# Expert loop of a token-mixing and expert layer: the down product of two blocks ago moved ahead of the turns

## The edit

In each step of the expert loop, TensorE does the down product of block n - 2 right after the up product of block n, and the turns of the activations of block n - 1 and of the tokens of block n + 2 come behind it. Behind the loop, the down product of the last block but one also goes ahead of the last turn. No other engine's program is changed.

```diff
@@ -2114,15 +2114,15 @@
                 up(n, par)
                 if isinstance(n, int) and n == 0:
                     turn_x(1, 1)
+                if known(n, 2):
+                    down(n - 2, par)
                 if known(n, 1):
                     turn_hid(n - 1, 1 - par)
                 if more:
                     turn_x(n + 2, par)
-                if known(n, 2):
-                    down(n - 2, par)
             second, last = over_blocks(pe, body)
+            down(second, 1)
             turn_hid(last, 0)
-            down(second, 1)
             down(last, 0)
```

## The program it belongs to

```python
def expert_block(args):
    tok, e = args
    xb = h_pad[tok]                                             # 128 x 1024
    hid = jax.nn.silu(xb @ w_gate[e]) * (xb @ w_up[e])          # 128 x 256
    return hid @ w_down[e]                                      # 128 x 1024

yb = lax.map(expert_block, (row_tok.reshape(n_blocks, MOE_BLOCK), block_e))
yb = yb.reshape(rows, d) * row_w[:, None].astype(yb.dtype)
return jax.ops.segment_sum(yb, row_tok, num_segments=t + 1)[:t]
```

## Where the time went without the edit

| | before |
|---|---|
| time, median of 3 runs | 1499.94 us (1496.29 to 1503.13) |
| the profiled execution | 1504.11 us, span 1502.4 us |
| PE busy | 1276.4 us (85%) |
| PEld busy | 1084.6 us (72%) |
| DVE busy | 1127.2 us (75%) |
| ACT busy | 876.2 us (58%) |
| POOL busy | 790.2 us (53%) |
| DMA | 334.94 MB, mean 223 GB/s |

### One profiled run, no edit

The page is one execution under the profiler, slowest core; times in us unless marked ns, Lnnn a source line. Parts: engine busy times, 40 slices in busy tenths (PEclk is TensorE's granted clock), DMA queues, the critical chain, the costliest instruction groups (busy, mean ns, idle before and its releaser), DMA issues. The chain is left out here.

```text
span 1502.4 us, 24141 instructions
## 1 busy us (share of the span) xinstructions
PE 1276.4 (85%) x6387; PEld 1084.6 (72%) x6387; DVE 1127.2 (75%) x1442; ACT 876.2 (58%) x1043; POOL 790.2 (53%) x643
## 2 busy tenths in 40 slices
PE   4787889986699879859999999999999999999920
PEld 3787888983588767647878787787878778787810
DVE  6925658744679976458979888897979888898818
ACT  7521201205535353248878778887878778887735
POOL 1127865804501335025767677676768667776720
PEclk9898989997799989969999999999999999999975
DMA  9232415256423245146999999999998999999647
GB/s 278 106 107 40 85 29 89 62 42 237 156 99 113 85 158 184 70 170 223 320 336 329 356 315 343 336 330 341 323 331 317 354 326 342 330 324 351 159 139 282
DMA packets 114164, 334.94 MB, mean 223 GB/s; under 512 B 30736, under 2 KB 61456, under 8 KB 89536
## 3 DMA queue, kind: packets, MB, share of 16 engines
q1 hardware_dynamic: 88928, 280.51, 52.4%
q0 software_dynamic: 24752, 53.73, 14.5%
q10 hardware_dynamic: 432, 0.07, 0.0%
HBM read 289.29 MB, written 71.14 MB: 240 GB/s over the span
## 5 line engine op out<-in xcount | busy, mean ns | idle before, releaser
L2142 DVE TENSOR_TENSOR moe_up_l<-rt_raw_up,moe_up_h 128x2048 fp32r<-128x2048 f32 x154 | 352.5, 2291 | 106.4 <-ACT moe_up_h L1959 106.1
L1959 ACT ACTIVATE moe_up_h<-rt_raw_up 128x2048 fp32r x154 | 294.2, 1912 | 119.3 <-DMA rt_raw_up<-in_w_up_dram 82.9
L2050 POOL DMA_INDIRECT acc<-moe_y,moe_idx_s x77 | 242.5, 3150 | 65.5 <-POOL moe_idx_s L2047 42.7
L2081 PE MATMUL moe_p_gu<-moe_up_h,moe_x_h 128*128 128x512 f32 x616 | 245.3, 398 | 2.5 <-DVE moe_x_l L2151 2.0
L2081 PE MATMUL moe_p_gu<-moe_up_l,moe_x_h 128*128 128x512 f32 x616 | 244.8, 397 | 0.0
L2081 PE MATMUL moe_p_gu<-moe_up_h,moe_x_l 128*128 128x512 f32 x616 | 244.5, 397 | 0.0
L2041 POOL DMA_INDIRECT moe_xg<-tok,moe_idx_g x79 | 175.2, 2218 | 63.6 <-POOL moe_idx_g L2038 61.8
L2163 DVE TENSOR_TENSOR moe_dn_l<-rt_raw_dn,moe_dn_h 128x2048 fp32r<-128x2048 f32 x77 | 175.9, 2285 | 5.9 <-ACT moe_dn_h L2005 5.8
L2093 PE MATMUL moe_p_dn<-moe_dn_h,moe_hid_h 128*128 128x512 f32 x308 | 132.1, 429 | 35.6 <-DVE moe_dn_l L2163 34.3
L2047 POOL COPY moe_idx_s<-keep_small 128x1 int32 (+1 forms) x77 | 103.1, 1339 | 110.2 <-ACT moe_y L1982 110.2
L2005 ACT ACTIVATE moe_dn_h<-rt_raw_dn 128x2048 fp32r x77 | 147.8, 1920 | 19.2 <-issue 8.6
(11 more groups left out here) (425 smaller groups left out, 2706.8 us busy)
## 6 DMA issues: line engine op xcount, KB each, us to landing
rt_raw_up<-in_w_gate_dram SPq DMA_DIRECT2D x64, 1024.0 KB, 9.5
rt_raw_up<-in_w_up_dram SPq DMA_DIRECT2D x64, 1024.0 KB, 12.9
rt_raw_dn<-in_w_down_dram SPq DMA_DIRECT2D x64, 1024.0 KB, 7.9
acc<-proj_ax SPq DMA_DIRECT2D x18, 512.0 KB, 2.6
final_x<-acc SPq DMA_DIRECT2D x18, 512.0 KB, 12.4
co_win<-in_w_in_dram SPq DMA_DIRECT2D x16, 512.0 KB, 4.9
resid<-trunk_x SPq DMA_DIRECT2D x9, 512.0 KB
proj_res<-resid SPq DMA_DIRECT2D x9, 512.0 KB, 3.3
```

Source lines behind the costliest of these rows:

```text
L1959: act.activation(up_h[:, par, half, :, :], raw_up[:, bass.ds(slot, 1), half, :, :].rearrange("p a k n -> p (a k) n"), ACT.Copy).then_inc(u ...
L2050: pool.indirect_dma_start(out=io.acc[par], in_=y[:, par, :], in_offset=None, out_offset=bass.IndirectOffsetOnAxis(ap=idx_s[:, par:par + 1] ...
L2081: mm = pe.matmul(p_gu[:, par, :].rearrange("p (a n) -> p a n", a=2), x, w, start=(i == 0), stop=(i == len(terms) - 1))
L2142: low = tt(up_l[:, par, half, :, :], raw_up[:, bass.ds(slot, 1), half, :, :].rearrange("p a k n -> p (a k) n"), up_h[:, par, half, :, :].b ...
```

## Measured

The edit cost 26.2% of the run time.

The kernel after takes 1896.08 us (median of 4 runs, 1891.22 to 1901.36) against 1501.54 us for the kernel before beside it: a ratio of 1.2622, 95% interval 1.259 to 1.2654, some 395 us slower. From the first to the last copy of a down product pass 755.0 us before and 1140.1 us after, so nearly all of it lies in the expert loop.

A forecast was written before the change was run, and what follows sets the result against it. The prediction took a loop of down product, turns, ScalarE and VectorE, about 12.0 us a step, to bound the expert loop. It summed 1500 + 146 (loop) + 30 (clock) to about 1676 us, range 1637 to 1745.

The forecast's parts named there:

- The loop's length: Expert loop, down product through turns to moe_dn_l and the next down product: 11.8 us a step, about 12.0 with hand-over.
- The count of 10.05 us for a step before: Expert loop before the change: 74 down products lie 10.05 us apart on average, TensorE nearly always having work.
- the loop's term: Expert loop: 1.95 us more in each of some 75 steps, 146 us in all.
- 1.15 us taken off the chain as a wait for weights: First turn to end of moe_dn_l: 10.11 us, 1.15 us of it a wait for weights, leaving 8.96 us of work.
- the clock, 30 us allowed: TensorE's matmuls slowed after a wait: 30 us, as if a quarter of the steps lost 1.6 us.
- The prediction's way to no loss: Expert loop: matrix copies run ahead of the turns, TensorE still sets the step; near 1498 us; same 0.03, faster 0.03.

## Review

### Why the prediction was right in the loop and wrong in the size

**The main cause.** The change closes a loop of one step: the down product holds back the turns; ScalarE and VectorE, in program order, do the turned data first and the down matrix's halves last; and the next down product needs those halves. With the down matrix's halves moved to the start of ScalarE's and VectorE's step, and TensorE's changed order kept, the kernel took 1495.12 us in place of 1896.08 us. A step grew from 9.93 us to 15.00 us, and 76 times 5.07 us is 385 of the 395 us. The prediction named this loop and its direction.

**The loop's length: right, for a loop without its two extras.** It was counted as 11.8 to 12.0 us a step, 146 us in all, from the down product (2.82 us) and the chain from the first turn to moe_dn_l (8.96 us). With TensorE kept running by filling matmuls and ScalarE's register loads out of the way, a step was 11.85 us, of which 2.88 us for the down product and 8.84 us for the chain in the step read, and the kernel 149 us slower than before. The count of 10.05 us for a step before is slightly off: its quotient is 10.07, and the copies of the down products lie 9.93 us apart; with 9.93 us the loop's term would have been 155 us.

**The step that failed first: 1.15 us taken off the chain as a wait for weights.** In the trace before, ScalarE was idle for 1.15 us before the first half of the up matrix, and the row named a weight DMA as its end. The prediction believed the name, and subtracted it. After the change DMA had room (a share of 0.65 against 0.94 between 700 and 1400 us), and the gap was still there, 1.30 us a step on average. It is ScalarE loading three register values, which begins beside the copies of the turned tokens and outlasts them; the trace before shows three loads of 0.28 us there. With these loads moved to where ScalarE waits anyway the gap was 0.0 us. In the loop it is paid every step: with TensorE kept running by matmuls without use, the kernel with the loads in place took 1758.31 us and the one with early loads 1653.33 us, 105 us apart. The two also differ in the number of these matmuls, 14 against 9, each fitted to the wait; but the chain from the first turn to the end of moe_dn_l shortened by as much, from 10.11 us in a step of the one to 8.84 us in a step of the other, and 76 times 1.27 us is 97 us.

**The term that was mis-sized: the clock, 30 us allowed, 138 us measured.** The prediction let a quarter of the steps lose 1.6 us. Measured, the clock was 0.50 throughout a whole down product behind a wait of 3.36 us, which then took 5.28 us in place of 2.82. That is one of the slowest, but every one of the loop's 76 down products was slowed, not a quarter of them: from the first matmul's start to the last one's they took 4.46 us on average against 2.59 us (the median before), 1.87 us more, and 76 times that is 142 us. As the down product is part of the loop, its slowness is not hidden: 14 matmuls without use in each step, which kept the clock at 1.00, brought the time from 1896.08 to 1758.31 us. "TensorE: Matmul & The Clock Gate" of the Trainium skill, section "HAM oscillation — how this bites in real kernels", describes a kernel in which every tile starts cold because each is preceded by a wait for a DMA. The trace agrees in the main: each of the 76 down products follows a wait, here for VectorE, and ran slow in part or throughout, though some began at full clock.

**The sum.** 149 us of loop, 105 us of loads and 138 us of clock make 392 us, against 395 us measured. That they add up proves nothing, since they are the differences along one row of kernels: 1504.72, 1653.33, 1758.31 and 1896.08 us. The split depends on the order, because the two extras feed each other: the loads taken out first saved 150 us (1745.89 us), since the shorter wait, 2.0 to 2.1 us in the steps read, let down products keep the clock for part of their matmuls (0.89 on average against 0.84), and the clock was then worth the other 93 us. What bears the account out is the step itself: 2.82 + 10.11 + 0.06 = 13.0 us, with the chain taken whole, and the 1.87 us of the slowed down product make 14.9 us; 15.00 us was measured.

**The rival that fell.** The prediction's way to no loss, matrix halves that run ahead of the turns, is not what ScalarE's program allowed; the kernel whose program was changed to allow it lost nothing.

### What to carry to other kernels

Before moving work ahead of a hand-over, write down the circle from that hand-over through the other engines' program orders and back, and add the moved work to it: once such a circle is longer than any engine's own work, it sets the step's length, however little each engine is busy. In such a circle an idle gap may be left out only when it is known to vanish; of a gap that recurs at the same size, step after step, ask first what the engine's queue does in it (here three register loads), whatever the row names as its end. And a TensorE that waits once in each step may run the work behind the wait at half clock, so that work should be priced at both levels if it lies in the circle.

### What the runs showed of the hardware that was not expected

Matmuls that nobody needs made the kernel faster, by 138 us of 1896, because they stood where TensorE had waited: the granted clock rose from 0.84 to 1.00 between 700 and 1400 us. The length of a wait alone did not tell when the clock falls: of two down products in a row behind waits of 3.36 us, one ran at 0.50 throughout and the other began at full clock and lost it after its first matmul, while in the kernel with early loads one product kept the full clock after 2.10 us and another lost it midway after 2.01 us. In the loop, matmuls of 512 columns started 0.43 us apart at half clock and 0.23 us apart at full. The Trainium skill puts this spacing at 426.7 and 215.7 ns ("TensorE: Matmul & The Clock Gate", section "Wait — 56ns, not 53.3ns?"). The first agrees; the second is 5 to 7% shorter than the 0.227 to 0.233 us that the trace shows.
